# A decoder layer on eight cores: low parts of the last layer's weights on one engine, one sum moved up, some loads asked for earlier and into other homes

## The diff under test

In the first layer, at item 2 alone, the sum `mix(dve, f, 0)` is done before the weight differences of item 3. In the last layer only the 16 chunks of the output projection keep their quarter on GpSimd; the low parts of all later chunks go to VectorE. The load of g0 is asked for when the first of the two latent-attention units has been applied, u0 after the second; the rows g2 and b2 go right behind the output weights, into the place of `kv`, and the temporaries that lay there move to the old places of g2 and b2. The slots of the fourth and fifth item trade places, and their loads wait for the first 12, and for all 16, chunks of the output projection instead of both for 16. The row gate3 is loaded last.

```diff
@@ -1377,9 +1377,12 @@
             if f > 2:
                 ffn.split_weight(dve, f, WEIGHTS[6])
                 weigh(3 * f - 9)
+            if f == 2:
+                ffn.mix(dve, f, 0)
             if f + 1 < FC:
                 ffn.mix_weights(dve, f + 1)
-            ffn.mix(dve, f, 0)
+            if f > 2:
+                ffn.mix(dve, f, 0)
             if f > 2:
                 weigh(3 * f - 8)
             ffn.mix(dve, f, 1)
@@ -2499,16 +2502,15 @@
         sp.wait_ge(self.scored, self.last_score[last] + 1)
         self.loads.after_keys(sp)
 
+        self.all_applied(sp, last - 1)
+        self.loads.after_first_values(sp)
         self.all_applied(sp, last)
         self.loads.after_values(sp)
 
         self.turned_in(sp, last + 1, TT - 1)
         self.loads.after_rows(sp)
 
-        self.all_applied(sp, last + 1)
-        self.loads.after_unit(sp)
         self.all_applied(sp, CMP_UNITS[1])
-        self.loads.at_end(sp)
 
     def pe(self, pe):
         for step in self.steps:
@@ -2812,20 +2814,16 @@
 
         def after_keys(self, sp):
             weights.load_w_out(sp)
-            rows_from_dram.load(sp, "g3", "b3")
+            rows_from_dram.load(sp, "g3", "b3", "g2", "b2")
+
+        def after_first_values(self, sp):
+            weights.load(sp, 0)
 
         def after_values(self, sp):
-            weights.load(sp, 0)
             weights.load(sp, 1)
 
         def after_rows(self, sp):
             weights.load(sp, 2)
-
-        def after_unit(self, sp):
-            rows_from_dram.load(sp, "g2")
-
-        def at_end(self, sp):
-            rows_from_dram.load(sp, "b2", "gate3")
 
     units = [sparse_unit(b, 0, b) for b in range(3)] + [latent_unit(3 + part, part) for part in range(2)]
     units += [sparse_unit(5 + b, 1, b) for b in range(3)]
@@ -2904,7 +2902,7 @@
     CHUNKS = 8
     SLOTS = 5
 
-    OVER_W_OUT = (3, 4)
+    OVER_W_OUT = {3: 2 * len(FIRST_HEADS), 4: len(OUT_CHUNKS)}
 
     def __init__(self, s, slots, w_out, w_out_dram, sources, hi, lo, heads, acc):
 
@@ -2949,7 +2947,7 @@
 
             self.wait_split(sp, self.end(self.items[n - self.SLOTS]))
         elif n in self.OVER_W_OUT:
-            self.wait_split(sp, self.end(self.before[-1]))
+            self.wait_split(sp, self.OVER_W_OUT[n])
         place = self.view(self.items[n])
         if kind == "d":
             place, src = place.rearrange("p (f e) n -> p f (e n)", e=2), self.wd[0, at:at + width, :].rearrange("(f p) n -> p f n", p=P)
@@ -2962,13 +2960,16 @@
         return self.first[item] + self.count(item)
 
     def by_pool(self, q):
-        return q % 4 == 3
+        return q < len(OUT_CHUNKS) and q % 4 == 3
+
+    def pool_chunks(self, chunks):
+        return min(chunks, len(OUT_CHUNKS)) // 4
 
     def wait_split(self, eng, chunks):
 
-        eng.wait_ge(self.split_dve, chunks - chunks // 4)
+        eng.wait_ge(self.split_dve, chunks - self.pool_chunks(chunks))
         if chunks >= 4:
-            eng.wait_ge(self.split_pool, chunks // 4)
+            eng.wait_ge(self.split_pool, self.pool_chunks(chunks))
 
     def wait_used(self, eng, item, halves=2):
 
@@ -3027,7 +3028,7 @@
         if self.by_pool(q):
             pe.wait_ge(self.split_pool, q // 4 + 1)
         else:
-            pe.wait_ge(self.split_dve, q - q // 4 + 1)
+            pe.wait_ge(self.split_dve, q + 1 - self.pool_chunks(q + 1))
         for m, (u, w) in enumerate(((u_hi, hi), (u_hi, lo), (u_lo, hi))):
             last = pe.matmul(out, u, w, start=(start and m == 0), stop=(stop and m == 2))
         last.then_inc(self.used, 1)
@@ -3057,6 +3058,7 @@
         heads.sp(sp)
         for n in range(3, len(ring.items)):
             ring.load(sp, n)
+        row_loads.load(sp, "gate3")
         for e in range(2):
             sp.wait_ge(finished, e + 1)
             sp.dma_start(out[:, halves[e]], x[:, halves[e]]).then_inc(stored, 16)
@@ -3270,7 +3272,7 @@
     @block.gpsimd
     def _(pool):
         heads.pool(pool)
-        for item in ring.before + ring.items[:-2] + [("t", 0)]:
+        for item in ring.before:
             ring.split_item(pool, item, True)
 
 
@@ -3371,10 +3373,10 @@
             late = alive.enter_context(Scope(nc, "late_kept", side="right"))
             out_hi, out_lo = late.sb("out_hi", [P, DC, P], F32R), late.sb("out_lo", [P, DC, P], F32R)
             with Scope(nc, "over_values") as over:
-                over_values = [over.sb(f"slot{1 - m}", [P, DC * HALF])[:, :] for m in range(2)][::-1]
+                over_values = [over.sb(f"slot{1 - m}", [P, DC * HALF])[:, :] for m in range(2)]
             v_m = alive.enter_context(Scope(nc, "values")).sb("v_m", [P, HEADS, TT, P], F32R)
             with Scope(nc, "last") as last:
-                rows = {name: last.sb(name, [P, D]) for name in ("x_own", "g2", "gate2", "b2")}
+                rows = {name: last.sb(name, [P, D]) for name in ("x_own", "silu", "gate2", "hidden")}
                 last.sb("compressed", [P, HALF])
                 slot2 = last.sb("slot2", [P, DC * HALF])[:, :]
                 homes = {"u": [last.sb(name, [P, DC, P], F32R) for name in ("u_hi", "u_lo")],
@@ -3398,12 +3400,13 @@
 
             rows = {name: place[:, :] for name, place in rows.items()}
             rows["y"], rows["g3"], rows["b3"] = kr[:, :], latent.ukv[:, 0, :], latent.ukv[:, 1, :]
+            rows["g2"], rows["b2"] = kv[:, 0, :], kv[:, 1, :]
             with Scope(nc, "finish") as s:
                 homes["norms"] = mid, last_norm
                 with Scope(nc, "banks") as banks:
                     acc = banks.ps("acc", [P, 2, HALF])
                     homes["gate_ps"], homes["turn_ps"], homes["up_ps"] = (banks.ps(n, [P, 2, HALF]) for n in ("gate", "turn", "up"))
-                over_keys = [k_m[:, 4 * m:4 * m + 4, :].rearrange("p h t -> p (h t)") for m in range(2)]
+                over_keys = [k_m[:, 4 * m:4 * m + 4, :].rearrange("p h t -> p (h t)") for m in (1, 0)]
                 ring = WeightRing(s, over_values + [slot2] + over_keys, k_m[:, :, :], w_out, (ffn2_wg, ffn2_wu, ffn2_wd), chunk_hi, chunk_lo,
                                   (out_hi, out_lo), acc)
                 row_loads = RowLoads(s, rows, x_dram, gate_dram[1:N_GATES, :], ln_g, ln_b)
@@ -3411,7 +3414,7 @@
                                   q_m, k_m, v_m, out_hi, out_lo, last_room, row_loads, ring)
                 finish(nc, "finish", s, block, heads, homes, row_loads, norm_cols, shift[:, 2, :], scale[:, 2, :], ident, ring,
 
-                       (q_m, kv[:, 0, :].rearrange("p (b n) -> p b n", b=2), kv[:, 1, :].rearrange("p (b n) -> p b n", b=2)), stored, out)
+                       (q_m, *(rows[name].rearrange("p (b n) -> p b n", b=2) for name in ("silu", "hidden"))), stored, out)
             sparse.__exit__(None, None, None)
```

## The program it belongs to

```python
for l in range(DEPTH):
    mod = jax.nn.silu(c) @ w_ada[l] + b_ada[l]
    sh1, sc1, g1, sh2, sc2, g2, sh3, sc3, g3 = jnp.split(mod[:, None, :], N_MOD, axis=-1)
    u = x * (1.0 + sc1) + sh1
    x = layer_norm(ALPHA * x + 0.5 * (1.0 + g1) * swiglu(u, ffn1_wg[l], ffn1_wu[l], ffn1_wd[l]), ln_g[l, 0], ln_b[l, 0])
    u = x * (1.0 + sc2) + sh2
    h = u @ w_in[l]
    ...
    y = jnp.concatenate([o_nsa, o_mla], axis=-1) @ w_out[l]
    x = layer_norm(ALPHA * x + (1.0 + g2) * y, ln_g[l, 1], ln_b[l, 1])
    u = x * (1.0 + sc3) + sh3
    x = layer_norm(ALPHA * x + 0.5 * (1.0 + g3) * swiglu(u, ffn2_wg[l], ffn2_wu[l], ffn2_wd[l]), ln_g[l, 2], ln_b[l, 2])
```

## Baseline

| what | us |
| --- | --- |
| median of 3 runs | 1079.27 (1077.22 to 1120.93) |
| profiled execution | 1077.45 |
| its span on the slowest core | 1075.9 |
| TensorE busy in the span | 1026.6 |
| VectorE busy | 811.5 |
| 1000 to 1020: TensorE, VectorE busy of 20; granted clock | 16.33, 19.37; 0.91 |
| 980 to 1000: TensorE, VectorE busy of 20; granted clock | 19.94, 20.00; 1.00 |

### Profiler output for the unedited kernel

One profiled execution on the slowest core, in us unless ns is written; L12 is line 12 of the kernel. 1 busy time (PEld: TensorE's weight loads), 2 busy tenths in 40 slices (PEclk: granted clock), 3 DMA queues, 4 the chain that ended last, 5 costly groups with the idle time before them and its releaser, 6 DMA issues. The chain is left out here.

```text
span 1075.9 us, 16916 instructions; the slowest of 8 cores (1071.6 to 1075.9 us)
## 1 busy us (share of the span) xinstructions
PE 1026.6 (95%) x4824; PEld 831.2 (77%) x4824; DVE 811.5 (75%) x1300; ACT 513.4 (48%) x881; POOL 145.3 (14%) x167
## 2 busy tenths in 40 slices
PE   4998999999999999999999999999999999989896
PEld 2776888888888888878887888899996557877685
DVE  4997777787787777769767889663745659888998
ACT  4562332323233323334574355452675546779794
POOL 0001000000000000000122000000000403524452
PEclk9999999999999999999999999999999999999998
DMA  8917445455354454579899520247331106499970
GB/s 263 329 35 245 157 144 189 139 170 182 130 185 156 140 190 141 176 217 303 243 294 298 172 79 1 68 100 230 106 116 33 41 1 233 124 315 321 320 273 21
DMA packets 86708, 185.01 MB, mean 172 GB/s; under 512 B 14397, under 2 KB 27085, under 8 KB 85722
## 3 DMA queue, kind: packets, MB, share of 16 engines
q1 hardware_dynamic: 75210, 148.24, 43.3%
q0 software_dynamic: 11408, 35.69, 11.1%
HBM read 169.37 MB, written 12.60 MB: 169 GB/s over the span
## 5 line engine op out<-in xcount | busy, mean ns | idle before, releaser
L711 PE MATMUL ffn_banks<-ffn1S_blends,ffn1A_t_hi 128*128 128x512 f32 x640 | 202.3, 397 | 4.2 <-DVE ffn1A_u L762 4.1
L711 PE MATMUL ffn_banks<-ffn1S_blends,ffn1A_b_hi 128*128 128x512 f32 x480 | 150.9, 395 | 0.6 <-ACT ffn1A_silu L780 0.6
L711 PEld LDWEIGHTS ffn_banks<-ffn1S_blends,ffn1A_t_hi 128*128 128x128 f32 x640 | 120.6, 189 | 34.5 <-issue 5.0
L711 PE MATMUL ffn_banks<-ffn1S_blends,ffn1A_t_lo 128*128 128x512 f32 x320 | 127.1, 397 | 0.0
L602 ACT ACTIVATE ffn1A_t_hi<-ffn1A_t 128x512 fp32r<-128x512 f32 x80 | 50.4, 632 | 146.0 <-PE ffn_banks L711 141.2
L711 PEld LDWEIGHTS ffn_banks<-ffn1S_blends,ffn1A_b_hi 128*128 128x128 f32 x480 | 89.9, 187 | 22.9 <-issue 1.0
L711 PE MATMUL ffn_banks<-ffn1S_blends,ffn1A_b_lo 128*128 128x512 f32 x240 | 94.8, 395 | 0.0
L968 PE MATMUL ffn_banks<-ffn1B_d_hi 128*128 128x512 f32 x188 | 73.5, 391 | 0.5 <-DVE ffn1B_d_lo L947 0.3
L1183 POOL DMA_DIRECT2D late_ada<-in_w_late x56 | 29.6, 529 | 325.6 <-DVE late_ada L1299 325.6
L968 PE MATMUL ffn_banks<-ffn1B_d_lo,ffn1B_d_hi 128*128 128x512 f32 x188 | 73.4, 390 | 0.0
L968 PE MATMUL ffn_banks<-ffn1B_d_hi,ffn1B_d_lo 128*128 128x512 f32 x188 | 73.3, 390 | 0.0
(11 more groups left out here) (496 smaller groups left out, 2429.8 us busy)
## 6 DMA issues: line engine op xcount, KB each, us to landing
late_ada<-in_w_late POOLq DMA_DIRECT2D x56, 512.0 KB, 5.0
ffn1E_early_room<-in_w_early SPq DMA_DIRECT2D x7, 1024.0 KB, 19.2
ffn_raw_g<-in_ffn_gu SPq DMA_DIRECT2D x12, 512.0 KB, 6.2
ffn_raw_u<-in_ffn_gu SPq DMA_DIRECT2D x12, 512.0 KB, 7.0
over_values_slot<-in_ffn_wg SPq DMA_DIRECT2D x3, 2048.0 KB, 11.7
hidden<-ffn1A_c SPq DMA_DIRECT2D x22, 256.0 KB, 2.3
hidden<-ffn1A_u SPq DMA_DIRECT2D x22, 256.0 KB, 2.7
ffn1R_pair<-in_ffn_wd SPq DMA_DIRECT2D x19, 256.0 KB, 8.6
```

The lines of the kernel that those rows point to most:

```text
L711: last = pe.matmul(out, b[w][:, cols], u[a][:, c, :], start=(not joins and c == 0 and m == 0), stop=(c == KC - 1 and m == 2), skip_group_c ...
```

## Forecast, written ahead of the run

TensorE sets the last layer's pace when fed, and was to be slowest again once VectorE sped up. Savings of 0.9, 5.5 to 6 and up to 2 us: of 8.5, 7 expected; 1071.5 us predicted, between 1067 and 1077.

## On the chip

Run time went down by 1.1%.

| | before | after |
| --- | --- | --- |
| median, us | 1078.95 (1077.22 to 1079.27, and one of 1120.93) | 1067.20 (1066.73 to 1068.04, 4 runs) |
| span of the slowest core in the profile, us | 1075.9 | 1066.4 |
| TensorE, VectorE, GpSimd busy, us | 1026.6, 811.5, 145.3 | 1022.4, 806.5, 96.1 |

The ratio is 0.9894, 95% interval 0.9882 to 0.9906: 11.4 us less, from the median of the other three of before, 1078.63 us, to 1067.20.

What follows compares the result with a forecast made beforehand.

Steps and rivals of the forecast that it cites:

- VectorE gets faster though it does more: Last layer: eight low parts alone on VectorE should cost 4.9 us where six beside GpSimd now cost 5.6.
- The strongest way to the other side: Last layer: if 0.93 us is not GpSimd's doing, 35 more low parts cost 33 us, about 25 on the path: 1103 us.
- The pause of TensorE in the middle of the layer and the low clock behind it: Last layer: next item starts 3.5 us later than the last six matmuls need, then takes 7.28 us instead of 5.5; both saved.
- Up to 2 us at the end: Last layer, last twelve chunks: up to 2 us more saved.
- Half a microsecond over the items before: Last layer, items before the pause: half a microsecond saved, making 5.5 to 6 us with the pause and slow item.
- of 8.5 us I expect 7, because VectorE keeps only 0.3 us of slack per item: Whole saving: 8.5 us discounted to 7 us, for VectorE's slack of only 0.3 us per item.
- The first layer, 0.9 us, with the pause staying: First feed-forward layer: second sum starts about 0.85 us earlier, TensorE's 4.15 us stall stays above 3 us; 0.9 us saved.
- The earlier loads, nothing: Earlier transfers fill a gap with idle queues, but no matmul waits for a transfer here; given no saving.
- The rival explanation: Last layer: without earlier loads most executions show a pair at 0.975 and take 1078 us or more; no chance given.

## Afterwards

### Why the prediction was right in its cause and too small in its size

The measured outcome, 11.4 us less (1078.63 to 1067.20 us, ratio 0.9894), has one main cause: GpSimd no longer works beside VectorE in the last feed-forward layer. Take the stretch from that layer's first rounded input to its last statistics, on cores with the full clock. It took 107.8 us before and 98.1 with the whole change; with only the low parts moved to VectorE it took 98.1 on five of six cores, and with only the loads changed 107.7 to 108.0. With the whole change, and GpSimd set to 35 operations whose results nobody reads, it took 126.0 to 127.7 and the kernel 1097.1 us.

The forecast was 1071.5 us, from 1067 to 1077. The measured median lies inside by 0.2 us, and two of the four executions (1066.73 and 1066.92) lie below: that the range held is in part luck. Its sum does not close either: the terms make 8.4 to 8.9 us, 7 of them give 1072.3, and the 1071.5 stands for 7.8 (from 1079.27).

- *VectorE gets faster though it does more: right.* The forecast took 0.61 us a low part alone and 0.93 beside GpSimd. Measured after: twelve in 7.31 us, eight in 4.90, none longer than 0.69 us on the profiled core where the longest had been 1.80.
- *The strongest way to the other side, that the 0.93 us is not GpSimd's doing and the kernel takes 1103 us: fell.* Unread work on GpSimd brought back the long low parts, 1.79 us.
- *The pause of TensorE in the middle of the layer and the low clock behind it, 5.3 us: right.* From the second down item to the fourth up item (d1 to u3) it is 17.02 us before and 11.80 after on one core, 5.2 less. The clock's part of it, 7.2 us for 24 matmuls instead of 5.8, is not there on every core of before. *Up to 2 us at the end: right*, 1.9.
- *Half a microsecond over the items before: too small.* From the first up item (u0) to d1 it was 1.1 us (34.98 to 33.87).
- *Left out: the first item.* The first gate item (g0) took 7.32 us before and 5.76 after on that core, 1.6 us. The granted clock was 0.83 there between 960 and 970 us before and 1.00 after. TensorE paused 0.9 and 1.4 us during the norm before, and only 1.4 in one piece after. This too goes with GpSimd: of the cores that came to this item with the full clock, 9 of 20 ran it at 0.76 where GpSimd made low parts, none of 52 where it no longer did, and all 8 at 0.79 or less with the unread operations. The other 11 of the 20 waited as long in the norm, so the pause alone does not say which core falls. Cores that kept the clock lost the time later, so the whole stretch, 107.7 to 107.9 us on seven of eight cores of before, is the better measure.
- *Left out: the norm, 1.0 us.* A VectorE instruction of eight columns on the chain took 1.24 us beside a GpSimd operation and 0.16 without. The forecast looked for GpSimd's cost only among the low parts, but it fell on this one as well.
- *The step that failed: "of 8.5 us I expect 7, because VectorE keeps only 0.3 us of slack per item".* The slack is indeed thin: after, three items took VectorE 15.7 us (1017.27 to 1032.95) and TensorE 16.9 (1014.66 to 1031.58), 0.4 us an item. But hardly anything was lost to it. Eight places let VectorE run ahead, and when it was held up for 2.5 us by the two 128x1024 instructions of the norm, TensorE lost 0.4 us: it started 0.1 us late, and 24 matmuls took 5.76 us instead of 5.50. All other full items from the second on took 5.5 us. In all 7.8 us had been forecast, of them about 7 in the last layer; that layer and its norm gave 10.7 us (117.8 to 107.1).
- *The first layer, 0.9 us, with the pause staying: right for the pause.* It fell from 3.52 to 2.55 us in the mean of eight cores. In the six profiles with the sum moved the mean was 2.4 to 2.9 us, in the five without 3.3 to 3.6. In whole times, on one chip, the mean of three full-clock executions was 1067.9 us without the moved sum and 1067.5 with it, which does not show 0.9: between single executions the start of the last layer moves by more, and the profiles of before and after reach it, in the mean of the cores, at the same 950.9 us.
- *The earlier loads, nothing: right where the clock is full*: 1067.37 and 1067.52 us without them, 1067.5 in the mean with them on the same chip. The queue was idle where they went, but no matmul had waited for it. What the forecast could not see is in the last section.

The Trainium skill, "SBUF — State Buffer", section "SBUF: two separate sides", says that VectorE and GpSimd share one pair of ports, taken as an exclusive lock for a whole instruction, and that on VectorE's side operations with two inputs in SBUF are among those that need it, against a GpSimd operation that reads SBUF. The traces agree: the median low part is 0.68 us beside GpSimd's work and 0.69 without; on core 7 of before, between 988 and 1008 us, seven low parts that began during a GpSimd operation took 1.22 to 1.80 us and each ended 0.54 to 0.56 us after it, which is a wait and not a slower rate; where VectorE's began first, or 0.01 us later, it kept its 0.68 us and GpSimd's took 1.80 or 1.85 instead; the eight-column instruction ended with GpSimd's operation; and the product with one input from TensorE's banks kept its 0.68 us.

### What to carry to other kernels

Before work is shared out between VectorE and GpSimd, take the price of it from the longest duration of VectorE's instructions, not from the median: here a quarter of the low parts on GpSimd cost VectorE more (some 0.8 to 1 us for each operation) than making them itself (0.61 us). Where a helper engine is taken off, count every instruction on the chain that ran beside it, also small ones. Before a discount is taken for a thin slack, compare the longest interruption of the engine with what it can have in store: here 2.5 us against eight chunks of 0.69 us of TensorE's time each. A wait is shortened by moving what the waiter waits for: the first of two sums moved, the second still stood behind the same transfer, and 2.5 of 3.5 us stayed.

### What the runs showed of the hardware

A third level of the clock: not 1.2 or 2.4 GHz, but a granted clock of 0.81 for a whole stretch, on pairs of neighbouring cores (once on all four pairs) while others of the same die kept 1.00. With the low parts alone moved, in the profile of the second chip, stretches of core 2 and then core 5 (PE, PEld, DVE, ACT, POOL busy, granted clock, DMA share, GB/s):

```profile
960.00:965.00 5.00, 3.62 (x17) 2.89 (x18) 4.34 (x12) 4.59 (x11) 0.00 (x0) 1.00 0.99 314
965.00:970.00 5.00, 5.00 (x22) 4.10 (x22) 5.00 (x10) 4.69 (x8) 0.00 (x0) 0.93 0.97 342
970.00:975.00 5.00, 5.00 (x21) 4.17 (x20) 5.00 (x9) 4.80 (x10) 0.00 (x0) 0.81 0.95 276
```
```profile
970.00:975.00 5.00, 5.00 (x24) 4.10 (x23) 5.00 (x10) 4.84 (x10) 0.00 (x0) 1.00 1.02 353
```

From its first gate item on TensorE was busy without a break before the clock fell, and the clock stayed at 0.81 to the end of the layer: 24 matmuls in 6.30 us instead of 5.50. That costs the kernel with fast low parts 11.8 us (109.9 instead of 98.1 in the stretch), but the old last layer only 2.8 (110.6 instead of 107.8): a lower clock shows most where TensorE is the slowest. The Trainium skill, "TensorE: Matmul & The Clock Gate", section "Seeing it yourself", tells of a peak-current limiter that grants 13/16 (81.2%) when three cores of a die run dense matmuls, and takes the whole die. The level agrees with 0.81. The rest does not: here it took pairs of cores, and in the profiled execution of the changed kernel all eight cores kept a mean of 0.993 or 0.994.

Whether the loads have to do with it stays open. The rival explanation was that the earlier loads keep the clock up in the last layer. A pair with a mean clock of 0.972 to 0.979, the mark of a last layer at 0.81 in the profiled executions, was seen in 18 of 25 executions with fast low parts and the old loads, and in none of 20 with fast low parts and the earlier loads. On the chips that ran both it was 6 of 9 against 0 of 4, and 3 of 6 against 0 of 12; the other nine of the 18 are from a chip on which no kernel with fast low parts and the earlier loads ran. So the count of this one mark speaks for the rival, but two things speak against it. The earlier loads with GpSimd's quarter showed the mark in 8 of 10. And the rival had the changed kernel undisturbed, while on the second of these chips 6 of 12 executions with the earlier loads had some pair of cores at a lower clock at some time, against 4 of 6 without (on the first 0 of 4 against 7 of 9). In the profiled one of 1083.37 us a pair fell earlier, before the last layer (0.79 to 0.81 in every stretch from 850 to 980 us). What in the order of the transfers could matter was not tried.
